# A hybrid step's last feed-forward slices taken tile by tile, norm roots as exp of ln, one product moved, weights stored in block order

## The edit

- The last slice of each FFN goes tile by tile: gate and up of tile t, down of tile t-1, the sum of squares of tile t-2. Squares of these norms are taken per feature on ScalarE alone, as each feature is added.
- Every root is exp(-0.5 ln(x)), two ScalarE operations, with no Sqrt and no reciprocal. RSTD has two buffers.
- In the SGU the output product of group g stands between V and U of group g+1. The first slice of the second FFN has buffers of its own, and its gate and up of tile 0 stand ahead of the last output product.
- Weights lie in DRAM in the order of the blocks, so that a partition's part of a block is one contiguous run.

```diff
-SPLIT = {("f0", 0), ("f0", 1)} | {(tag, t) for tag in ("s", "f1", "y") for t in range(NT)}
+SPLIT = {("f0", 0), ("f0", 1)}
+
+FINE = ("s", "f1", "y")
 
...
-    w_pw1 = din("w_pw1", [D, 2 * D])
-    w_pw2 = din("w_pw2", [D, D])
-    w_in = din("w_in", [D, 2 * D])
-    w_out = din("w_out", [D, D])
-    w_gate = din("w_gate", [2, D, DFF])
-    w_up = din("w_up", [2, D, DFF])
-    w_down = din("w_down", [2, DFF, D])
+    w_pw1 = din("w_pw1", [8, 128, 8 * 256])
+    w_pw2 = din("w_pw2", [4, 128, 8 * 256])
+    w_in = din("w_in", [4, 128, 8 * 512])
+    w_out = din("w_out", [2, 128, 8 * 512])
+    w_gate = din("w_gate", [2, 128, 8 * DFF])
+    w_up = din("w_up", [2, 128, 8 * DFF])
+    w_down = din("w_down", [2, 128, 8 * DFF])
...
+    def layer_blocks(l, slices):
+        return [(kind, l, c0, n) for (c0, n) in slices for kind in ("gate", "up", "down")]
+
+    GROUPS = [[0], [1], [2], [3, 4]]
+    M_V, M_U, M_O = [], [], []
+    LOADS += layer_blocks(0, FFN0[1:])
+    L_M1 = len(LOADS)
+    for g in range(5):
+        if g < 4:
+            M_V.append(len(LOADS))
+            LOADS += [("in", 1024, 512), ("in", 1536, 512)]
+        if g > 0:
+            M_O.append(len(LOADS))
+            LOADS += [("out", 0, 512), ("out", 512, 512)]
+        if g < 4:
+            M_U.append(len(LOADS))
+            LOADS += [("in", 0, 512), ("in", 512, 512)]
+    L_F1 = len(LOADS)
+    LOADS += layer_blocks(1, FFN1[1:])
+    KEPT = [M_V[0], M_V[0] + 1, M_U[0], M_U[0] + 1, M_O[0], M_O[0] + 1]
...
     def tensor_program():
         def norm(tag, t, late=True):
-            PE.wait_ge(a_sq.sem, a_sq.at(tag, t))
+            n = TILES[t][1]
+            pb = take(a_rstd, tag, t)
+            if tag not in FINE:
+                PE.wait_ge(a_sq.sem, a_sq.at(tag, t))
             if (tag, t) in SPLIT:
                 PE.wait_ge(p_sq.sem, p_sq.at(tag, t))
-            n = TILES[t][1]
-            pb = take(a_root, tag, t)
-            mm(pb[:, :n], [(ONESM[:], ht(t, c, late=late)) for c in range(8)]).then_inc(m_norm.sem, m_norm.put(tag, t))
+            for c in range(8):
+                if tag in FINE:
+                    PE.wait_ge(a_sq.sem, a_sq.at(tag, t, c))
+                ins = PE.matmul(pb[:, :n], ONESM[:], ht(t, c, late=late), start=(c == 0), stop=(c == 7))
+            ins.then_inc(m_norm.sem, m_norm.put(tag, t))
 
...
                 for t in range(NT):
                     for m in range(8):
                         down(l, s + first, ring(i + 2), nj, m, t)
-                    if s == len(slices) - 1:
-                        hook(t)
-            hook(NT)
+
+        def ffn_end(l, slices, first, base, tag):
+
+            s = len(slices) - 1
+            nj = slices[s][1] // 128
+            i = base + 3 * s
+            for jj in range(3):
+                PE.wait_ge(*ring_landed(i + jj))
+            for t in range(NT + 2):
+                if t < NT:
+                    for j in range(nj):
+                        gate_up(l, s + first, ring(i), ring(i + 1), j, t)
+                if 1 <= t <= NT:
+                    for m in range(8):
+                        down(l, s + first, ring(i + 2), nj, m, t - 1)
+                if t >= 2 and (tag == "y" or t < NT):
+                    norm(tag, t - 2)
 
 
...
-        ffn(0, FFN0[1:], 1, 0, lambda i: norm("s", 0) if i == 1 else None)
+        ffn(0, FFN0[1:], 1, 0)
+        ffn_end(0, FFN0[1:], 1, 0, "s")
...
-                for hf in range(2):
-                    if t == group[0]:
-                        PE.wait_ge(*ring_landed(i0 + hf))
+
+        def v_product(gi):
+            i0 = M_V[gi]
+            for hf in range(2):
+                PE.wait_ge(*ring_landed(i0 + hf))
+            for t in GROUPS[gi]:
                 nb = 64 if t == 4 else 128
...
+
+        def o_product(gi):
+            i0 = M_O[gi]
             for m in range(8):
                 if m % 4 == 0:
...
+        for gi in range(4):
+            v_product(gi)
+            if gi == 0:
+                norm("s", 3)
+                norm("s", 4)
+            else:
+                o_product(gi - 1)
+            u_product(gi)
+            if gi > 0:
+                norm("f1", gi - 1)
+            s_product(gi)
+
+
+        fg, fu, fd = col_view(FB[0], 256), col_view(FB[1], 256), row_view(FB[2], 256)
+        for i in range(2):
+            PE.wait_ge(fb_in[i].sem, fb_in[i].at())
+        for j in range(2):
+            gate_up(1, 0, fg, fu, j, 0)
+        o_product(3)
+        for t in range(1, NT):
+            for j in range(2):
+                gate_up(1, 0, fg, fu, j, t)
+            if t == 1:
+                norm("f1", 3)
+                norm("f1", 4)
+        PE.wait_ge(fb_in[2].sem, fb_in[2].at())
+        for t in range(NT):
+            for m in range(8):
+                down(1, 0, fd, 2, m, t)
+        ffn(1, FFN1[1:], 1, L_F1)
+        ffn_end(1, FFN1[1:], 1, L_F1, "y")
...
+        def fine_squares(tag, t):
+            for c in range(8):
+                key = {"s": ("d", 0, 5, c, t), "f1": ("o", 7, t), "y": ("d", 1, 5, c, t)}[tag]
+                ACT.wait_ge(v_x.sem, v_x.at(*key))
+                ACT.activation(out=ht(t, c), in_=xtile(t, c), func=AF.Square).then_inc(a_sq.sem, a_sq.put(tag, t, c))
+
+        def rstd(tag, t):
             n = TILES[t][1]
             ACT.wait_ge(m_norm.sem, m_norm.at(tag, t))
-            if roots:
-                last, key = roots[-1]
+            if len(normed) >= 2:
+                last, key = normed[-2]
                 ACT.wait_ge(last.sem, last.at(*key))
-            roots.append((v_yf, (t, 7)) if tag == "y" else (v_h, (tag, t, 7)))
-            ACT.activation(out=RSTD[:, :n], in_=PSB(a_root, tag, t)[:, :n], func=AF.Sqrt, bias=rms_eps(), scale=1.0).then_inc(
-                a_root.sem, a_root.put(tag, t))
+            R = RSTD[len(normed) % 2]
+            if tag == "c":
+                R = RSTD[0]
+                if normed:
+                    last, key = normed[-1]
+                    ACT.wait_ge(last.sem, last.at(*key))
+            elif len(normed) % 2 and tag == "f0":
+                ACT.wait_ge(v_hist.sem, v_hist.at("products", 7, 1))
+            normed.append((v_yf, (t, 7)) if tag == "y" else (v_h, (tag, t, 7)))
+            ACT.activation(out=R[:, :n], in_=PSB(a_rstd, tag, t)[:, :n], func=AF.Ln, bias=rms_eps(), scale=1.0).then_inc(
+                a_rstd.sem, a_rstd.put(tag, t))
+            ACT.wait_ge(a_rstd.sem, a_rstd.at(tag, t))
+            ACT.activation(out=R[:, :n], in_=R[:, :n], func=AF.Exp, scale=-0.5).then_inc(a_rstd.sem, a_rstd.put(tag, t, "done"))
...
+        def ffn_end(l, slices, first, tag):
+            s = len(slices) - 1
+            for t in range(NT + 2):
+                if t < NT:
+                    for j in range(slices[s][1] // 128):
+                        silu(l, s + first, j, t)
+                if 1 <= t <= NT:
+                    fine_squares(tag, t - 1)
+                if t >= 2 and (tag == "y" or t < NT):
+                    rstd(tag, t - 2)
...
+        for gi in range(4):
+            v_gelu(gi)
+            v_scale(gi)
+            if gi == 0:
+                rstd("s", 3)
+                rstd("s", 4)
+            if gi == 3:
+                ACT.wait_ge(v_vn.sem, v_vn.at("v", 4))
+                ACT.copy(out=VB[4][:64, :], in_=V4[:64, :]).then_inc(a_vb.sem, a_vb.put())
+            if gi > 0:
+                fine_squares("f1", gi - 1)
+            u_gelu(gi)
+            if gi > 0:
+                rstd("f1", gi - 1)
+        for j in range(2):
+            silu(1, 0, j, 0)
+        for t in GROUPS[3]:
+            fine_squares("f1", t)
+        for t in range(1, NT):
+            for j in range(2):
+                silu(1, 0, j, t)
+            if t == 1:
+                rstd("f1", 3)
+                rstd("f1", 4)
+        ffn(1, FFN1[1:], 1)
+        ffn_end(1, FFN1[1:], 1, "y")
...
-        def rstd(tag, t):
-            n = TILES[t][1]
-            DVE.wait_ge(a_root.sem, a_root.at(tag, t))
-            DVE.reciprocal(out=RSTD[:, :n], in_=RSTD[:, :n]).then_inc(v_rstd.sem, v_rstd.put(tag, t))
...
+
+        def scaled(tag, t):
+
+            DVE.wait_ge(a_rstd.sem, a_rstd.at(tag, t, "done"))
+            R = RSTD[0] if tag == "c" else RSTD[len(normed) % 2]
+            normed.append((tag, t))
+            return R[:, :TILES[t][1]]
+
+        def apply(tag, t, gcol, R, c0=0, c1=8, late=True):
             for c in range(c0, c1):
-                DVE.scalar_tensor_tensor(out=ht(t, c, late=late), in0=xtile(t, c), scalar=vcol(gcol, c), in1=RSTD[:, :n],
+                DVE.scalar_tensor_tensor(out=ht(t, c, late=late), in0=xtile(t, c), scalar=vcol(gcol, c), in1=R,
                                          op0=ALU.mult, op1=ALU.mult).then_inc(v_h.sem, v_h.put(tag, t, c))
 
         def norm(tag, t, gcol, late=True):
-            rstd(tag, t)
-            apply(tag, t, gcol, late=late)
+            apply(tag, t, gcol, scaled(tag, t), late=late)
 
...
```

(138 more changed lines are left out.)

285 lines of the change are left out of this document (105 added, 180 removed).

## The computation

```python
def _rmsnorm(x, g):
    xf = x.astype(jnp.float32)
    y = xf * lax.rsqrt(jnp.mean(xf * xf, axis=-1, keepdims=True) + RMS_EPS)
    return (y * g.astype(jnp.float32)).astype(x.dtype)
...
def _sgu_mixer(h, w_in, b_in, ln_g, ln_b, w_s, b_s, w_out, b_out):
    z = jax.nn.gelu(h @ w_in + b_in, approximate=False)          # (B, L, 2*D_SGU)
    u, v = z[..., :D_SGU], z[..., D_SGU:]
    v = _layernorm(v, ln_g, ln_b)
...
    mixed = jnp.einsum('hts,bnshd->bnthd', w, vc) + jnp.transpose(b_s[:, :c])[:, :, None]
    out = (u * mixed.reshape(B, L, D_SGU)) @ w_out + b_out
    return out, v

def _swiglu(h, w_gate, w_up, w_down):
    return (jax.nn.silu(h @ w_gate) * (h @ w_up)) @ w_down
...
    for i in range(DEPTH):
...
        xp = xp + op
        xp = xp + _swiglu(_rmsnorm(xp, ffn_norm_g[i]), ffn_w_gate[i], ffn_w_up[i], ffn_w_down[i])
```

## The kernel as it stood

| what | before |
|---|---|
| median time of three runs | 1763.38 us |
| profiled execution | 1764.77 us |
| its span on the slowest core | 1763.5 us |
| TensorE matmul busy | 1533.3 us (87%) |
| VectorE busy | 933.1 us (53%) |
| ScalarE busy | 392.6 us (22%) |
| GpSimd busy | 262.5 us (15%) |
| reciprocals of norms, VectorE | 25 of 2792 ns in the mean, 69.8 us |
| DMA packets | 128136, of them 115508 under 2 KB |

### One profiled run, no edit

The page is one execution under the profiler, slowest core; times in us unless marked ns, Lnnn a source line. Parts: engine busy times, 40 slices in busy tenths (PEclk is TensorE's granted clock), DMA queues, the critical chain, the costliest instruction groups (busy, mean ns, idle before and its releaser), DMA issues.

```text
span 1763.5 us, 23998 instructions; the slowest of 8 cores (1733.6 to 1763.5 us)
## 1 busy us (share of the span) xinstructions
PE 1533.3 (87%) x8314; PEld 731.4 (41%) x8314; DVE 933.1 (53%) x1328; ACT 392.6 (22%) x612; POOL 262.5 (15%) x158
## 2 busy tenths in 40 slices
PE   4788846869899999999977978798999999999983
PEld 1354423523344444444433434344444444444441
DVE  3389747674652625262557676574514252525268
ACT  3143552542211010101012222242010101010111
POOL 4176435510000000000011101001000000000011
PEclk9799978989999999999988989798788999999996
DMA  8872273550331313140336733232403131313013
GB/s 180 164 165 56 66 156 63 87 137 1 48 49 37 51 22 56 17 60 1 48 73 114 173 96 119 72 78 37 72 1 49 25 48 25 49 24 49 1 48 149
DMA packets 128136, 121.96 MB, mean 69 GB/s; under 512 B 5684, under 2 KB 115508, under 8 KB 126968
## 3 DMA queue, kind: packets, MB, share of 16 engines
q0 software_dynamic: 50800, 48.60, 19.8%
q1 hardware_dynamic: 77224, 71.83, 14.3%
HBM read 140.83 MB, written 29.88 MB: 97 GB/s over the span
## 4 chain that ended last, share of the span: by engine, by line
PE 74%; DVE 15%; issue 5%; ACT 4%; DMA 2%; SPq 0%; POOL 0%; DVEq 0%; ACTq 0%; POOLq 0%
PE ps L279 68%; DVE HT L868 3%; PE ps L382 3%; DVE RSTD L862 3%; PE ps L338 2%; DVE PR L919 2%; DVE XT L993 1%; ACT CONV L689 1%; DVE YF L1211 1%; DVE HCV L954 1%; DVE CONV L938 1%; DMA XT<-xt 1%; DVE HT L1193 1%; DVE VB L1179 1%; DVE CONV L941 1%
## 5 line engine op out<-in xcount | busy, mean ns | idle before, releaser
L279 PE MATMUL ps<-HT,RB 128*128 128x512 bf16 x3328 | 767.8, 393 | 37.9 <-ACT RSTD L616 14.5
L279 PEld LDWEIGHTS ps<-HT,RB 128*128 128x128 bf16 x3328 | 329.9, 100 | 446.7 <-issue 123.5
L279 PE MATMUL ps<-HID,RB 128*128 128x512 bf16 (+1 forms) x1600 | 304.9, 352 | 12.6 <-DVE XT L993 11.6
L993 DVE TENSOR_TENSOR XT<-ps,XT 128x512 f32<-128x512 f32 (+1 forms) x480 | 270.4, 594 | 58.8 <-PE ps L279 58.6
L279 PEld LDWEIGHTS ps<-HID,RB 128*128 128x128 bf16 x1600 | 140.7, 100 | 176.3 <-issue 50.4
L986 DVE TENSOR_TENSOR HID<-ps,SGB 128x512 bf16<-128x512 f32 (+1 forms) x110 | 65.4, 598 | 257.3 <-PE ps L279 257.0
L986 DVE TENSOR_TENSOR HID<-ps,SG 128x512 bf16<-128x512 f32 (+1 forms) x110 | 65.2, 598 | 237.2 <-PE ps L279 231.4
L1247 POOL TENSOR_TENSOR W<-IDS,WV 128x1152 bf16<-128x1152 bf16 x64 | 153.7, 2432 | 68.7 <-PE ps L382 60.7
L706 ACT ACTIVATE SGB<-ps 128x512 f32<-128x512 f32 (+1 forms) x110 | 57.3, 522 | 408.1 <-PE ps L279 407.4
L706 ACT ACTIVATE SG<-ps 128x512 f32<-128x512 f32 (+1 forms) x110 | 57.5, 522 | 382.6 <-PE ps L279 382.2
L279 PE MATMUL ps<-HT,RA 128*128 128x512 bf16 x512 | 123.4, 395 | 12.9 <-DVE XT L976 6.7
(11 more groups left out here) (129 smaller groups left out, 962.5 us busy)
## 6 DMA issues: line engine op xcount, KB each, us to landing
RB<-wsc_in SPq DMA_DIRECT2D x12, 1024.0 KB, 6.0
RB<-w_gate POOLq DMA_DIRECT2D x10, 1024.0 KB, 10.8
RB<-w_up POOLq DMA_DIRECT2D x10, 1024.0 KB, 12.4
RB<-w_down POOLq DMA_DIRECT2D x9, 1024.0 KB, 16.9
y_p<-YF SPq DMA_DIRECT2D x8, 1024.0 KB, 3.9
RA<-w_pw POOLq DMA_DIRECT2D x12, 512.0 KB, 10.1
XT<-xt SPq DMA_DIRECT2D x6, 1024.0 KB, 10.4
RB<-wsc_out SPq DMA_DIRECT2D x6, 1024.0 KB, 8.4
```

Source lines behind the costliest of these rows:

```text
L279: ins = PE.matmul(out, lhs, rhs, start=(i == 0), stop=(i == n - 1))
L993: DVE.tensor_tensor(out=xtile(t, m), in0=PSB(v_x, "d", l, s, m, t)[:, :n], in1=xtile(t, m), op=ALU.add).then_inc(v_x.sem, v_x.put("d", l, ...
```

## Forecast, written ahead of the run

TensorE was taken to bound the kernel, with gains where it does not run full: 85 us (900 to 1400 us), 23 (end) and 10 (ahead of 700 us), 118 in all, so 1763 - 118 = 1645 us, range 1612 to 1685.

## On the chip

Change in run time: -5.6%.

The changed kernel takes 1668.78 us in the median, against 1767.76 us for the kernel before: a ratio of 0.944, 95% interval 0.938 to 0.950. In some executions of the kernel before, among them the profiled one, pairs of cores run for some 165 us at a lower clock and end at about 1760 us while the other cores end at 1734 to 1742 us; three later executions without this took 1742.1 to 1742.3 us, and against those the change is worth some 73 us.

The account below looks back on a forecast made before the run.

Parts of the forecast that it names:

- new matmuls under the waits: 900 to 1400 us: next tile's gate and up under a norm, V under the gating, U under the next norm; 85 us.
- The new root: Ahead of 700 us: a 2.79 us reciprocal gives way to one ScalarE operation; about eight norms, 10 us, contiguous weights included.
- 288 us of work in 500: 900 to 1400 us: VectorE has 288 us of work in that stretch and was said to keep pace.
- 85 us were expected between 900 and 1400 us: End of first FFN, SGU, start of second FFN: 70% of up to 119 us idle or lost clock is gained.
- 119 us of idle time and lost clock: 900 to 1400 us: TensorE busy 437.6 of 500 us at clock 0.87, about 381 us of work at full clock.
- The moved output product: SGU: V of the next group goes under the gating; the output product's waits for gated products were 13.6 us.
- 23 us were expected at the end: From 1700 us: going tile by tile, the last 64 us become about 41.
- The estimate of 18 us: Kernel's end: about two tiles' outputs and a store remain behind the matmuls, some 18 us.
- four final norms behind the last slice: From 1700 us, kernel before: four of five final norms hang behind the last slice, TensorE busy 31.7 of 64 us.
- Weights in block order: Ahead of 700 us: contiguous weights, counted inside the 10 us of the norms and layer norms, with no size of their own.
- The rival it named: Tile-by-tile order: ScalarE and VectorE pace it, waits return, clock near 0.87, some 25 us gained, 1740 us; no separate chance.

## Review

### Why the prediction was right in its sum and wrong in its terms

The forecast was 1645 us from 1763, range 1612 to 1685, and the kernel takes 1668.8. The mechanism that it put first, new matmuls under the waits, is not what made most of the time: **the main cause is that the reciprocals of the norms are gone from VectorE.** With Sqrt and reciprocal put back and all else as changed the kernel takes 1728.8 us, 60 us more. With Exp of Ln alone in the kernel before it takes 1696 to 1700 us in three of four executions, against 1742.2. A reciprocal of 128x512 took 3.35 us and an Exp 0.63 us; there were 20 of the large ones, 67 us of VectorE's work, and most of it was in TensorE's way.

Point by point:

- **The new root was put at 1 to 2 us for each of about eight norms ahead of 700 us, 10 us in all.** This is the term that failed. The stretch ahead of the first FFN's second slice became 25.3 us shorter on core 2, whose clock was not lowered in either profile, and the roots account for it: with them put back it took 523 to 530 us by core, against 494.7 to 500.4. The price was also read from a mean over two shapes (2.79 us; a full tile is 3.35). And the new root was not priced at all in the later stages, where it is worth 8 us in the first FFN's last slice, 15 in the SGU and 8 at the end.
- **The reciprocals cost by their place in VectorE's order, not by the norm's own chain.** A useless reciprocal behind each norm, which no norm reads, took the kernel to 1722.0 us: 53 of the 60 us. VectorE is busy for only half of the span, and the prediction took 288 us of work in 500 as proof that it keeps pace. But its program runs in order: what follows a norm, hidden products and additions that free PSUM banks, comes 3.35 us later, and TensorE stands (6.9 us in place of 3.08 at one such spot).
- **85 us were expected between 900 and 1400 us, as 70% of 119 us of idle time and lost clock (70% is 83).** The stages from the first FFN's last slice up to the second FFN's last slice gave 37 us on core 2 (736.0 to 698.8 us). On the slowest core they gave 61 us (760.1 to 698.9), because in the kernel before that core had a granted clock of 0.81 from 1210 to 1375 us with TensorE full, where core 2 of the same execution had 0.99: some 24 us that no idle time made. Whether the change itself keeps cores from this lower clock was not tried.
- **The moved output product was credited with covering the wait for gated products; it costs 7 us.** With the output product O and the norm behind it in their old places and all else as changed the kernel takes 1661.5 us. In the changed order that norm stands right ahead of the gating in VectorE's program, and the next V needs banks that hold S until VectorE has gated them, so TensorE waits 5.5 us where O had waited 2.1.
- **23 us were expected at the end from going tile by tile; the stage gave 9.2, and they come from the roots**: with the last slices in plain order it takes 122.0 us, as with the change (122.3), and with the roots put back 130.7. The estimate of 18 us behind the matmuls left out that the last tiles' norms go one after the other through ScalarE and VectorE: down of the last full tile ended at 1640.4 us of 1666.9. Nor were there four final norms behind the last slice before: its matmuls ended at 1735.5 us, and the products of three norms came after that.
- **Weights in block order** are worth 3 us at most (1672.2 us with row order). The prediction had them inside its 10 us.
- **The rival it named, VectorE and ScalarE pacing the new order so that only some 25 us are won, comes near to what happens without the new root**: the changed order with Sqrt and reciprocal takes 1728.8 us, 13 us less than the kernel before. It is VectorE that sets this pace, as the useless reciprocals show.

So the sum came close by luck. On the slowest cores of the two profiles the three terms measured 26, 61 and 9 us, 97 in all, where 10, 85 and 23 were forecast: the first was too low by 16 us and the others too high by 24 and 14. And 24 of the 61 us hang on the lower clock of that execution of the kernel before; against its 1742.2 us without it the change is worth 73 us, not 118.

What remains open: beyond the roots, the rest of the change is worth some 27 to 31 us in the order with Exp of Ln, and 7 more once O is back in its place. The plain last slices (4 us) and the weights (3 us) are small parts of it. Most of it lies in the SGU stretch, from its first V to the second FFN's second slice: 302.0 us with the new roots alone in the kernel before, 273.4 us with everything but the moved O. TensorE's idle time in it fell by 16 us (302.0 less 272.4 us busy, against 273.4 less 259.8). It waited 9.4 us for roots in the one and 2.2 in the other, 4.7 and none for GpSimd's squares, 9.3 and 6.3 for gated products. Its busy time fell by 12.6 us, at a granted clock of 0.94 and 0.97 and with 16 matmuls fewer, sums of squares that now stand in the stage before. Which part of the change brought this was not tried alone; candidates, only argued, are the norms made earlier, squares taken feature by feature without GpSimd, and the second FFN's first slice in buffers of its own.

One part of the change is not in its list: VectorE no longer builds the SGU's tables inside the first FFN's last slice but at 587 us. In the kernel before they stood between its additions of two tiles:

```profile
901.22 4.88 DVE L993 TENSOR_TENSOR XT<-ps,XT 128x512 f32<-128x512 f32 x8
906.01 1.22 DVE L1115 TENSOR_TENSOR WM<-SCR,TRI 128x1024 bf16<-128x1024 f32 x1
907.15 4.08 DVE L1118 TENSOR_TENSOR BDB<-SCR,TR 64x512 bf16<-64x512 f32 x1
...
919.87 4.86 DVE L993 TENSOR_TENSOR XT<-ps,XT 128x512 f32<-128x512 f32 x8
```

The first additions end at 906 us and the next begin at 919.9, while TensorE waits 13.1 us. What the move is worth was not tried alone; with the tables still there and the new roots that stage takes 71.7 us, against 68.4 in the changed kernel.

The Trainium skill, page "ScalarE: Activation LUTs", section "Table sets: the hidden batching unit", says that Ln and Exp share one table set, so that the pair needs one load. The trace agrees: 17 loads of 1283 ns stand ahead of a Ln and none ahead of an Exp, so the second operation costs only its own 0.63 us. The same page's section "What it computes" advises, in place of the function Rsqrt, a reciprocal on VectorE followed by a Sqrt. In this kernel that is slower by 60 us than Exp of Ln, which that sentence does not weigh, and the measurement decides.

### What to carry to other kernels

An engine at half of the span can still set the time: read what stands behind a long instruction in its program, and count that instruction in full wherever the bottleneck engine waits for what follows. Price it by the row of its own shape, not by a mean over shapes. When a product is moved under a wait, check whose PSUM banks the moved product will be given; it may wait for the same thing. And before lost clock is counted as gain, compare the stretch with another core.

### What the hardware showed that was not expected

The reciprocal's time follows its width: 3351 ns for 512 columns and 553 ns for 64, while an addition of 128x512 with an operand in PSUM took 0.69 us.

In the kernel before, the clock of single pairs of cores fell to 0.81, neither of TensorE's two levels (1.2 and 2.4 GHz), in one stretch, the same matmuls running on the others at full clock. Core 2 and core 5 of one execution, 1210 to 1375 us:

```profile
1210.00:1375.00 165.00, 161.76 (x880) 73.89 (x879) 75.45 (x138) 22.98 (x43) 5.02 (x6) 0.99 0.25 41
```

```profile
1210.00:1375.00 165.00, 162.66 (x743) 70.12 (x742) 72.17 (x128) 19.62 (x35) 5.01 (x6) 0.81 0.28 42
```

Both had just waited for GpSimd's squares, 4.66 and 4.62 us, and were then full, yet core 5 did 743 matmuls where core 2 did 880. What starts it was not tried. The Trainium skill, page "TensorE: Matmul & The Clock Gate", section "Part 1: The HAM clock gate", names a third level of 13/16 for a whole die; 0.81 agrees with the level, but here cores 4 and 5 fell to it while core 6 of their die stood at 1.00 (1225 to 1250 us).

One multiply of VectorE, into the table BDB, took 4.08 us in the kernel before and 0.67 us in the changed kernel. In the first a square of GpSimd ran beside it (906.25 to 910.69 us), and in the second GpSimd had no tensor work; with the new roots alone it again took 4.08 us beside a square of 4.44 us. That the one held up the other fits these rows but was not tried.
